# Two trunk layers on one core: expert residual by banks, norms 2 and 4 with a token-wise scale, first projection piece by k, final scale in the output copies

**Profiler page.** One profiled execution on the slowest core, in us unless ns is written; L12 is line 12 of the kernel. 1 busy time (PEld: TensorE's weight loads), 2 busy tenths in 40 slices (PEclk: granted clock), 3 DMA queues, 4 the chain that ended last, 5 costly groups with the idle time before them and its releaser, 6 DMA issues.

```text
span 1011.7 us, 12701 instructions
## 1 busy us (share of the span) xinstructions
PE 955.1 (94%) x5190; PEld 585.7 (58%) x5190; DVE 267.3 (26%) x546; ACT 202.2 (20%) x413; POOL 49.8 (5%) x57
## 2 busy tenths in 40 slices
PE   5899999999999999999999799999979999999995
PEld 3577756866775445555553368877864444555533
DVE  2446552254424300000000424224151000000004
ACT  2224323222313200000000324114032000000003
POOL 0601220000001000000000000000110000000000
PEclk9799999999999999999999899999979999999997
DMA  9997457487497999999999542441827999999951
GB/s 364 339 363 243 145 178 256 162 304 274 167 399 295 422 392 424 424 425 424 425 424 410 186 125 84 128 163 53 342 105 299 393 423 425 425 425 425 424 248 42
DMA packets 84740, 302.88 MB, mean 299 GB/s; under 512 B 5261, under 2 KB 53143, under 8 KB 53975
## 3 DMA queue, kind: packets, MB, share of 16 engines
q1 hardware_dynamic: 76880, 295.91, 74.3%
q10 hardware_dynamic: 7047, 5.49, 1.7%
q0 software_dynamic: 768, 0.83, 0.4%
HBM read 298.81 MB, written 3.41 MB: 299 GB/s over the span
## 4 chain that ended last, share of the span: by engine, by line
PE 89%; DMA 4%; DVE 4%; ACT 1%; issue 1%; SPq 1%; DVEq 0%; POOL 0%; ACTq 0%
PE ps L317 86%; PE ps L494 3%; DMA ring<-in_w_in_even_dram 2%; DMA conv<-in_w_ada_dram 2%; DVE hT L1590 0%; SPq L335 0%; DVE rstd L1560 0%; DVE hT L1566 0%; DVE tiny L1920 0%; ACT wide L1469 0%; DVE xT L1772 0%; DVE wide L2001 0%; ACT wide L1328 0%; DVE xT L1596 0%; DVE wide L1993 0%
## 5 line engine op out<-in xcount | busy, mean ns | idle before, releaser
L317 PE MATMUL ps<-ring,wide 128*64 128x512 f32 x768 | 171.0, 594 | 1.5 <-ACT wide L1464 1.5
L317 PE MATMUL ps<-hT,ring 128*128 128x256 f32 x576 | 128.7, 381 | 0.5 <-DMA ring<-in_w_in_even_dram 0.5
L317 PEld LDWEIGHTS ps<-hT,ring 128*128 128x128 f32 x576 | 108.1, 190 | 21.4 <-issue 6.0
L317 PE MATMUL ps<-conv,wide 128*64 128x512 f32 (+1 forms) x400 | 116.8, 585 | 0.9 <-DVE wide L1956 0.9
L317 PEld LDWEIGHTS ps<-ring,wide 128*64 128x64 f32 x768 | 53.7, 137 | 107.1 <-issue 105.1
L317 PEld LDWEIGHTS ps<-conv,wide 128*64 128x64 f32 x400 | 37.6, 137 | 74.3 <-issue 71.9
L317 PE MATMUL ps<-wide 128*128 (+4 forms) x480 | 75.8, 332 | 1.6 <-DVE wide L1993 1.6
L2001 DVE TENSOR_TENSOR wide<-wide,ps 128x512 f32<-128x512 f32 x16 | 16.8, 1053 | 203.3 <-PE ps L317 203.3
L317 PEld LDWEIGHTS ps<-wide,xtok 128*128 128x128 f32 x512 | 60.0, 196 | 13.7 <-issue 9.7
L317 PEld LDWEIGHTS ps<-wide 128*128 128x128 f32 (+1 forms) x480 | 59.2, 165 | 13.6 <-issue 4.4
L317 PE MATMUL ps<-wide,xtok 128*128 (+1 forms) x512 | 63.0, 283 | 2.5 <-ACT wide L1469 1.5
(11 more groups left out here) (276 smaller groups left out, 915.7 us busy)
## 6 DMA issues: line engine op xcount, KB each, us to landing
ring<-in_w_down_exp_dram SPq DMA_DIRECT2D x64, 1024.0 KB, 11.4
conv<-in_w_gate_exp_dram SPq DMA_DIRECT2D x48, 1024.0 KB, 12.5
ring<-in_w_ada_dram SPq DMA_DIRECT2D x44, 1024.0 KB, 8.2
ring<-in_w_up_exp_dram SPq DMA_DIRECT2D x32, 1024.0 KB, 16.8
qT<-in_w_gate_exp_dram SPq DMA_DIRECT2D x16, 1024.0 KB, 15.1
zs<-in_w_up_exp_dram SPq DMA_DIRECT2D x16, 1024.0 KB, 14.9
yatt<-in_w_up_exp_dram SPq DMA_DIRECT2D x16, 1024.0 KB, 16.2
ring<-in_w_in_even_dram SPq DMA_DIRECT2D x14, 1024.0 KB, 7.1
```

The source lines that it names most:

```text
L317: return pe.matmul(out, lhsT, rhs, start=first, stop=last, skip_group_check=shared)
```

**Timings so far.**

| what | value |
|---|---|
| median of three runs | 1014.57 us |
| the profiled execution's own time | 1013.47 us |
| its span in the profile | 1011.7 us |
| mean granted TensorE clock | 0.978 of full speed |
| TensorE busy | 955.1 us (94%) |
| VectorE busy | 267.3 us (26%) |
| ScalarE busy | 202.2 us (20%) |
| GpSimd busy | 49.8 us (5%) |
| share of the chain of waits: TensorE, DMA, VectorE, ScalarE | 89%, 4%, 4%, 1% |
| read from HBM, mean over the span | 298.81 MB, 299 GB/s |

**Computes.**

```python
def rms_norm(x, w):
    xf = x.astype(F32)
    y = xf * lax.rsqrt(jnp.mean(xf * xf, axis=-1, keepdims=True) + EPS)
    return (y * w.astype(F32)).astype(x.dtype)

def modulate(x, norm_w, shift, scale):
    return rms_norm(x, norm_w) * (1 + scale) + shift

def gla_layer(h, w_in, ...):                     # layer 1's mixer
    q, k, v, r, lr_f, lr_b = jnp.split(h @ w_in, ODD_SPLITS, axis=-1)
    g_f = log_sigmoid(lr_f @ w_gk2_f + b_gk_f) / GLA_GATE_NORM
    ...

def hier_moe(h, ...):                            # top 2 of 16 experts, a weight for each
    hg = jnp.einsum('td,edf->tef', t, w_gate)
    hu = jnp.einsum('td,edf->tef', t, w_up)
    act = jax.nn.silu(hg) * hu * combine[:, :, None]
    return jnp.einsum('tef,efd->td', act, w_down).reshape(b, l, d)
# each layer: x = x + gate * mixer(modulate(x)); x = x + gate * moe(modulate(x)); at the end rms_norm(x, final_norm_w)
```

**Patch.**

- Expert residual: the last scatter marks each bank when its two tiles are done (`summed`), and the residual waits for its bank alone. VectorE no longer waits for the whole scatter before it reads `need` and takes the branch for overfull experts.
- Norms 2 and 4 take a statistic with tokens on the partitions (`stat`, two columns for each token group), a root and a reciprocal of 128 x 4 values, and, for norm 2, the two products of `spread`, whose result VectorE reads from PSUM bank 5.
- The first projection piece of either layer goes by k, both halves for each k (`piece_by_k`); in layer 1 the low-rank product of the same k goes with it. The products with `fold`, the low-rank copy and the gate products now follow the second piece.
- Norm 4: GpSimd multiplies `xT` by the final weight, TensorE turns the product, and the copies out of PSUM (two on ScalarE, two on VectorE) apply the token's reciprocal. The output is stored in four parts instead of two.

```diff
@@ -186,6 +186,7 @@
         PARTS2 = rstd[:, 0:2, :].rearrange("p a t -> p (a t)")[:, 0:T + NS]
         GATT_BANK, REST_BANK = (5, 6, 7, 0), (7, 0, 3, 4)
         OUT_BANK = ((1, 2, 5, 6), (5, 6, 1, 2))
+        STAT_BANK = {1: 0, 2: 0, 3: 0, 4: 4}
         TOK_BANK = (1, 2, 0, 3)
         TOK_ORDER = (0, 2, 1, 3)
         CT_BANK = (4, 5, 6, 4)
@@ -405,10 +406,11 @@
                                 sp.dma_start(ring[:, c, :], expert(l, e, c)).then_inc(S(f"o{l}_landed"), 16)
 
                     sp.wait_ge(S(f"o{l}_used"), (NE * (T // CAP - 1) + 1) * PER_EXPERT)
-            for s in range(NS):
-                sp.wait_ge(S("y_tok"), 2 * s + 2)
-                sp.dma_start(O[s][0], xtok[:, s, :]).then_inc(S("y_stored"), 16)
-            sp.wait_ge(S("y_stored"), 32)
+            for a in range(2):
+                for s in range(NS):
+                    sp.wait_ge(S("y_high" if a else "y_low"), s + 1)
+                    sp.dma_start(O[s][0][:, 512 * a:512 * a + 512], xtok[:, s, 512 * a:512 * a + 512]).then_inc(S("y_stored"), 16)
+            sp.wait_ge(S("y_stored"), 64)
 
 
         SET_UP = 7
@@ -483,6 +485,9 @@
                     pool.wait_ge(S("h_mult"), 2 * l + a + 1)
                     pool.tensor_tensor(hT[:, 4 * a:4 * a + 4, tk(1)], hT[:, 4 * a:4 * a + 4, tk(1)],
                                        mods[:, l, 24 + 4 * a:28 + 4 * a, 1:2].broadcast_to([P, 4, P]), ALU.add).then_inc(S("h_sample"), 1)
+            for k in range(KT):
+                pool.wait_ge(S("x_ready"), 4 * KT + k + 1)
+                pool.tensor_tensor(XG[:, k, 0:T], xT[:, k, :], feat[:, FINN + k:FINN + k + 1].broadcast_to([P, T]), ALU.mult).then_inc(S("xg"), 1)
 
 
         @block.tensor
@@ -537,6 +542,34 @@
             def wait_h(i, k):
 
                 pe.wait_ge(S("h_ready"), (i // 2 * KT + k + 1) * NS)
+
+            def stat(i, k):
+
+                pe.wait_ge(S("sq"), KT * i + k + 1)
+                for s in range(NS):
+                    last = mm(pe, ps[:, STAT_BANK[i], 2 * s:2 * s + 2], hT[:, k, tk(s)], C(MEAN_D)[:, 0:2], k == 0 and s == 0, k == KT - 1, shared=True)
+                if k == KT - 1:
+                    last.then_inc(S("ss"), 1)
+
+            def spread(count):
+
+                pe.wait_ge(S("rstd_tok"), count)
+                for s in range(NS):
+                    last = mm(pe, ps[:, 5, tk(s)], tiny[:, RTOK + 2 * s:RTOK + 2 * s + 1].broadcast_to([P, P]), C(IDENT), True, True)
+                last.then_inc(S("rstd_all"), 1)
+
+            def piece_by_k(n, b, i, also=None):
+
+                wait_landed(pe, n)
+                for k in range(KT):
+                    wait_h(i, k)
+                    if also is not None:
+                        part = mm(pe, ps[32 * (k % 4):32 * (k % 4) + 32, 0, 0:T], also[:, k, :], hT[:, k, :], k < 4, k >= 4)
+                        if k == KT - 1:
+                            part.then_inc(S("parts"), 1)
+                    for m in range(2):
+                        last = mm(pe, ps[:, b, m * T:(m + 1) * T], slot(n, KT)[:, k, m * P:(m + 1) * P], hT[:, k, :], k == 0 and m == 0, k == KT - 1, shared=True)
+                used(last)
 
             def router_sums(l, k):
 
@@ -556,8 +589,6 @@
                 if m == 0:
                     wait_landed(pe, n)
                 for k in range(KT):
-                    if n == in_pos(0, 0) and m == 0:
-                        wait_h(0, k)
                     if n >= pos["o", 4] and n <= pos["o", 7] and m == 0:
                         pe.wait_ge(S("yatt"), GROUPS if k >= 6 else GROUPS - 1)
                     if n == out_pos(0) and m == 0:
@@ -614,7 +645,10 @@
                     last.then_inc(S("h0_turned"), 1)
 
                 for j in range(6):
-                    w_in(j)
+                    if j:
+                        w_in(j)
+                    else:
+                        piece_by_k(pos["w", 0], w_bank(0), 0)
                     if j == 2:
                         pe.wait_ge(S("small_in"), SMALL)
                         narrow(0, wdt)
@@ -898,13 +932,15 @@
                             last = turn(ps[:, turned_bank(s, a), i * P:(i + 1) * P], W(4)[:, s * D + (4 * a + i) * P:s * D + (4 * a + i + 1) * P])
                         last.then_inc(S("gy_turned"), 1)
 
-                narrow(2, wlr)
-                project(0)
+                for k in range(KT):
+                    stat(2, k)
+                spread(2)
+                piece_by_k(in_pos(1, 0), 1, 2, wlr)
+                project(1)
                 pe.wait_ge(S("parts_copied"), 3)
                 for d in range(2):
                     last = mm(pe, ps[0:16, 0, d * T:(d + 1) * T], fold[:, 16 * d:16 * d + 16], PARTIAL, True, True)
                 last.then_inc(S("lr_raw"), 1)
-                project(1)
                 pe.wait_ge(S("lr"), 1)
                 for c in range(4):
                     d = c % 2
@@ -987,10 +1023,7 @@
                     last = mm(pe, ps[:, 4, 64 + 32 * s:96 + 32 * s], PARTS2[:, T + s:T + s + 1].broadcast_to([P, P]), fold[:, :], True, True)
                 last.then_inc(S("logits"), 1)
                 fill(33, 34)
-                pe.wait_ge(S("rstd_tok"), l + 1)
-                for s in range(NS):
-                    last = mm(pe, ps[:, 5, tk(s)], tiny[:, RTOK + 2 * s:RTOK + 2 * s + 1].broadcast_to([P, P]), C(IDENT), True, True)
-                last.then_inc(S("rstd_all"), 1)
+                spread(2 * l + 1)
                 fill(34, 36)
                 for n, g in enumerate(TOK_ORDER):
                     s, a = g // 2, g % 2
@@ -1052,12 +1085,13 @@
                                       DISP[:, bass.ds(i * P + s * D, P)], s == 0, s == 1)
                     last.then_inc(S("gathered"), 1)
 
-                def scatter(i, begin=False):
+                def scatter(i, begin=False, end=False):
 
                     for m in range(KT):
                         last = mm(pe, ps[:, 4 + m // 2, (m % 2) * T:(m % 2 + 1) * T], YS[:, m * P:(m + 1) * P],
                                   CT[:, bass.ds(i, 1), :], begin and m % 2 == 0, False, shared=True)
-                    last.then_inc(S("scattered"), 1)
+                        if end and m % 2:
+                            last.then_inc(S("summed"), 1)
 
                 def pair(i, first=False, final=False, begin=False):
 
@@ -1115,7 +1149,7 @@
                     pair(i)
                 pair(PAIRS - 1, final=True)
                 pe.wait_ge(S("ys"), (l + 1) * PAIRS * 2)
-                scatter(PAIRS - 1)
+                scatter(PAIRS - 1, end=True)
 
 
                 pe.wait_ge(S("need"), l + 1)
@@ -1163,15 +1197,16 @@
             ada_turn(0)
             even()
             moe(0)
-            norm(2)
             odd()
             moe(1)
-            norm(4)
-            pe.wait_ge(S("y_normed"), KT)
-            for g in range(4):
-                for k in range(4):
-                    last = turn(ps[:, 1 + g, k * P:(k + 1) * P], hT[:, (g % 2) * 4 + k, tk(g // 2)])
-                last.then_inc(S("y_turned"), 1)
+            pe.wait_ge(S("x_ready"), 4 * KT + 2)
+            for k in range(KT):
+                stat(4, k)
+                pe.wait_ge(S("xg"), 2 * KT + k + 1)
+                for s in range(NS):
+                    last = turn(ps[:, 2 * s + k // 4, (k % 4) * P:(k % 4 + 1) * P], XG[:, k, tk(s)])
+                    if k % 4 == 3:
+                        last.then_inc(S("y_turned"), 1)
 
 
         @block.scalar
@@ -1206,22 +1241,27 @@
                     act.wait_ge(S("logits"), i // 2 + 1)
                 else:
                     act.wait_ge(S("ss"), i // 2 + 1)
+                if i:
+                    act.wait_ge(S("sqrt_table"), i)
+                    stats = ps[:, STAT_BANK[i], 0:4] if i % 2 == 0 else ps[:, 4, 0:64].rearrange("p (s n) -> p s n", s=NS)[:, :, 20:22]
+                    act.activation(tiny[:, RMS:RMS + 4].rearrange("p (s n) -> p s n", s=NS), stats if i % 2 else stats.rearrange("p (s n) -> p s n", s=NS), ACT.Sqrt, bias=eps[:, :]).then_inc(S("rms"), 1)
+                else:
+                    act.activation(rstd[:, 0, :], ps[:, 0, 0:T], ACT.Sqrt, bias=eps[:, :]).then_inc(S("rms"), 1)
                 if i % 2:
-                    act.wait_ge(S("sqrt_table"), i)
-                    act.activation(tiny[:, RMS:RMS + 4].rearrange("p (s n) -> p s n", s=NS),
-                                   ps[:, 4, 0:64].rearrange("p (s n) -> p s n", s=NS)[:, :, 20:22], ACT.Sqrt, bias=eps[:, :]).then_inc(S("rms"), 1)
                     for k in range(KT):
                         act.wait_ge(S("h_mult"), i + k // 4)
                         act.activation(hT[:, k, tk(0)], hT[:, k, tk(0)], ACT.Identity, bias=mods[:, i // 2, 24 + k, 0:1]).then_inc(S("h_prompt"), 1)
-                    return
-                act.activation(rstd[:, 0, :], ps[:, 0, 0:T], ACT.Sqrt, bias=eps[:, :]).then_inc(S("rms"), 1)
-                if i < 4:
-
+                elif i < 4:
                     l = i // 2
```

(42 more changed lines are left out.)

**Outcome.** New time over old: 0.9891, so faster.

| kernel | median us (lowest to highest) | ratio to before, 95% interval |
|---|---|---|
| before | 1014.86 (1013.01 to 1016.33), 4 runs | 1 |
| after | 1003.67 (1003.12 to 1004.48), 4 runs | 0.9891 [0.9873, 0.9909] |

A forecast was written before the change was run, and what follows sets the result against it. At both places changed, the bound was one serial chain from a mixture-of-experts layer's last scatter to the next dense work; elsewhere TensorE. Net 5 us between layers and 11 at the end sum to 16 us: 998.5 us, range 995 to 1003.

The forecast's parts named there:

- 5 between the layers: Between the layers: an 8.6 us earlier end of the first products, less 2.7 us clock and 0.8 us copy, net 5 us.
- The residual by banks, 3.8 us earlier: Between the layers: residual starts near 563.9 us, after a quarter of the scatter, and ends near 569.2, 3.8 us earlier.
- Norm 2's short chain, first hT 6.6 us earlier: Between the layers: the four-column statistic's shorter chain gives first hT at 572.3 us, where the narrow product began at 578.92.
- 24 products of 0.45 us, 10.8 us.: Layer 1's narrow product and first piece, interleaved: 24 products of 0.45 us take 10.8 us instead of 12.7.
- The lower clock, 2.7 us: Between the layers: granted clock of 0.55 will now hit dense work and take back some 2.7 us.
- the exposed copy, 0.8 us: Between the layers: the low-rank copy, formerly under a projection piece, is exposed for 0.8 us.
- The end, 11 us: Kernel's end: residual ends near 993.2 us, transposes near 994.5, scaled copies near 996.1 instead of 1008.60; net 11 us.
- the 1 to 2 us allowed: Kernel's end: four stores instead of two, issued one after another, cost 1 to 2 us.
- Layer 0's first piece brings nothing: Kernel's start: the piece waited for its weights until 52.8 us, long after its norm, so interleaving brings nothing.
- The slower outcome, TensorE at the low clock through the next two pieces: After layer 1's interleaving: low clock, GpSimd and VectorE slowing each other, late expert weights; about 1020 us, chance 0.02 slower.

**Why the prediction was wrong.**

The direction was right and the size was not: 16 us were forecast, 11 of them at the end and 5 between the layers, and 11.2 measured. The main cause of the gain is the shortened end. With the end's change alone (norm 4 by token, the scaled copies, and layer 1's residual by banks) the kernel took 1004.81 us against 1015.0 before, 10.2 us less; the rest of the change added 1.1 us. The main cause of the shortfall is the interleaving of layer 1's first piece with the low-rank products, and the order behind it: with that order alone put back, and all else of the change kept, the kernel took 998.15 us, 5.5 us less than the 1003.67 of the whole change. That this is close to the 998.5 forecast is luck: the forecast was for the interleaved kernel, and its terms came out otherwise.

Up to the gate products 2.3 us were gained between the layers where 5 had been forecast. The first product came 1.7 us later than forecast, the interleaved products took 2.1 us more, and the lower clock in them cost 0.9 us less than reckoned.

Point by point:

- **The residual by banks, 3.8 us earlier.** Right. It started 1.2 us after the scatter's start instead of 4.9 between the layers, and 1.2 instead of 4.6 at the end, and took 5.25 us as before.
- **Norm 2's short chain, first hT 6.6 us earlier.** Right in kind, too large. The first product came 11.15 us after the scatter's start, before 16.07; 9.45 had been forecast, without a term for each step. Among the steps, the two spreading products took 1.20 us, at the lower clock (0.71 with the products with fold between the halves, where the clock fell later), and the last statistic ended 0.7 us behind its square.
- **"24 products of 0.45 us, 10.8 us."** This is the step that failed. Every product was priced as one of 128 columns and 256 rows that runs alone, and their order as free. Dense, the eight low-rank products take 1.00 us together (all eight behind the piece), and before the change they ran while hT was still arriving, so their time was covered in part by that wait. Between the piece's products each k costs 1.61 us at the full clock, 12.9 us for eight, where piece and low-rank products one after the other cost 7.1 + 1.0 = 8.1 us. With the low-rank products moved behind the piece the gate products came 4.9 us earlier after the scatter, though the kernel only 2.7 us (1001.01 us), since later stretches ran at the lower clock. The price is that of putting narrow products between wide ones, and of losing the overlap among the narrow ones. The page "TensorEngine Tiling (Array Packing)" of the Trainium skill, Key Properties, says that tiles run in parallel and that a change of the tiling mode drains TensorE. The trace agrees with both as far as it goes: 1.00 us for eight products side by side, and idle times of 0.3 to 0.4 us in the weight loads at each change; no run separates the two parts of the price. The trace of the kernel before had held the right price of products side by side, in layer 0, where eight low-rank products stand behind a piece (timeline):

```profile
59.99 1.07 PE L317 MATMUL ps<-hT,wdt 128*32 128x256 f32 x16
```

- **The lower clock, 2.7 us, and the exposed copy, 0.8 us.** The copy was right (0.68 us). The lower clock cost about 1.8 us in the first piece (14.7 us against 12.9), less than reckoned, but there were two more stretches that the forecast had not counted. Behind the gate products two pieces took 15.77 us instead of 14.08, and the router of layer 1 up to its last scatter took 1.4 us more (247.25 us from the last router sums to the last scatter's start, 245.88 before). With the products with fold between the halves of the second piece, the wait before the gate products was gone, the stretch behind them ran at 2.4 GHz, and the kernel took 1000.14 us. In the profiled executions the 2.3 us that were gained up to the gate products had become 0.6 at the last router sums of layer 1 and a loss of 0.7 at its last scatter. The part in the router is not shown to come from the change: with the end's change alone, which leaves this stretch as it was, it took 1.1 us more than before too.
- **The end, 11 us.** Nearly right: 9.7 us in the traces, 10.2 by the run of that part alone. The transposes ended 8.7 us after the scatter's start, not 7.4: TensorE takes 0.62 us a tile for statistic and transposes together, can begin only behind the scatter, and from then on sets the pace itself. From the end of the last copy to the end of the span it was 4.5 us with four stores and 3.1 with two, so the extra stores cost 1.4 us, within the 1 to 2 us allowed.
- **Layer 0's first piece brings nothing.** Borne out as far as the traces go: layer 0's last scatter starts at 562.67 us in a kernel of the new end without this interleaving, and at 562.30 to 562.70 in the four kernels with it.
- **The slower outcome, TensorE at the low clock through the next two pieces.** Part of the mechanism came, and cost 1.7 us in those pieces. The rest did not: VectorE's residual took 5.25 us with GpSimd at work beside it, as before, TensorE never waited for a weight transfer after 600 us, and the clock stood at 1.00 from 764 to 981 us in both kernels.

What stays open is when exactly the clock falls. It fell in or behind the gate products in both profiled kernels that wait before them, and in one of four that do not. In the router of layer 1, which is the same in all six kernels, the mean granted clock over the 20 us behind the last router sums was 0.66 in three and 0.74 in the three others (the kernel before, the one with the order of before, and the one with the low-rank products behind the piece), and the way from there to the last scatter took 246.3 to 246.7 us in the first three and 245.3 to 245.4 in the others. That is one execution of each kernel, so what sorts them is not shown. The page "TensorE: Matmul & The Clock Gate" of the Trainium skill, in the section What's actually happening, says that the number of slow products at a kernel's start varies from run to run of one kernel; no run here shows that for a start.

**What to carry to other kernels.**

Products with narrow weights belong side by side, or into a wait for their input, and not between wide ones: here that choice was worth 5.5 us together with the wait it opened and the lower clock in later stretches. Taking the wide piece by k, with the narrow products behind it, brought the gate products 1.5 us earlier than the old order did, but the kernel took 2.9 us more (1001.01 against 998.15), at the lower clock in what followed. A stage that is to be interleaved should be priced from rows in the order in which it will run; the sum of single products gave 10.8 us where the chip took 12.9, and 8.1 in the better order. At a kernel's end nothing hides a chain, so a reciprocal of 128 x 4 values in place of 128 x 256, a scale moved into the copies, and a residual that starts at its first finished bank came through almost whole together (9.7 of 11 us); no run separates them.

**What the runs showed of the hardware that was not expected.**

- Eight products of 32 weight columns and 256 rows in float32, written to four groups of 32 PSUM partitions, took 1.00 us side by side; between wide products they took 0.55 us each.
- Products that stream two columns through weights of 128 columns followed each other every 0.112 us at the full clock (float32, two instructions a product), so a statistic of four instructions still took 0.45 us a tile. Between the layers its last two tiles waited for their squares.
- After some microseconds of short products and waits TensorE met the next dense stage at 1.2 GHz: the first interleaved k took 2.97 us, the second 2.05, the others 1.61. Part of the saving in front of the dense stage was paid back so, here 1.8 us.
